# Decay attention in chunks of 128 tokens in place of 64, with one more level of halves

### What is the reference?

```python
def gla_chunked(q, k, v, log_a):
    ...
    def step(state, inp):
        qi, ki, vi, gi = inp
        b = jnp.cumsum(gi.astype(jnp.float32), axis=2)
        o_inter = jnp.einsum('bhtd,bhde->bhte', qi * jnp.exp(b), state)
        diff = b[:, :, :, None, :] - b[:, :, None, :, :]
        decay = jnp.exp(jnp.where(causal, diff, -jnp.inf))
        scores = jnp.einsum('bhtd,bhsd,bhtsd->bhts', qi, ki, decay)
        o_intra = jnp.einsum('bhts,bhse->bhte', scores, vi)
        b_last = b[:, :, -1:, :]
        k_dec = ki * jnp.exp(b_last - b)
        new_state = (jnp.exp(b_last[:, :, 0, :])[..., None] * state
                     + jnp.einsum('bhsd,bhse->bhde', k_dec, vi))
        return new_state, o_inter + o_intra
```

### Which lines change?

The chunk is 128 tokens, so 256 tokens are two chunks. There are seven levels of halves (64 to 1) and the diagonal. The eight value lines fill levels 0 to 3, two each; of the four index-query lines level 4 has two and levels 5 and 6 one each. Only the first chunk's keys are decayed to the chunk's end and turned (4 transposes in place of 8), there is one state for each head (copied, not chained), and only the second chunk's queries meet it: for each head one state product in place of three, and two products with the state in place of six.

```diff
--- before.py
+++ after.py
@@ -49,11 +49,12 @@
 
 DFF = 2816
 FT = DFF // P
-GH, GDK, GDV, CHUNK = 4, 128, 256, 64
+
+GH, GDK, GDV, CHUNK = 4, 128, 256, P
 LOWRANK, TAU = 16, 16.0
 SH = 8
 TOPK = min(256, SEQ // 4)
-HALVES = (32, 16, 8, 4, 2, 1)
+HALVES = (64, 32, 16, 8, 4, 2, 1)
 TAKEN = -3.0e38
 
 RAW = 3
@@ -290,8 +291,7 @@
 SCORES = [(f"layer{_l}", *j) for _l in range(DEPTH) for j in JOBS[_l]]
 SCORES += [("mixer", "alpha", i) for i in range(2)]
 SCORES += [("mixer", "level", n, t) for n in range(len(HALVES) + 1) for t in range(TILES)]
-SCORES += [("mixer", "kdt", t) for t in range(TILES)]
-SCORES += [("mixer", "state", h, c) for h in range(GH) for c in range(2)]
+SCORES += [("mixer", "kdt")] + [("mixer", "state", h) for h in range(GH)]
 SCORES += [("mixer", "dots", t, h) for t in range(TILES) for h in range(SH)]
 SCORES += [("mixer", "dsa", h, t) for h in range(SH) for t in range(TILES)]
 SCORE = {k: i for i, k in enumerate(SCORES)}
@@ -391,9 +391,9 @@
 LINE_READ[(_m, "ckv")] = ("ckv_raw", 1)
 RESULT_READ[(_m, "index_w")] = ("index_w_ready", 1)
 RESULT_READ[(_m, "rel")] = ("row_ready", 1)
+SCORE_READ[(_m, "kdt")] = ("kdt_ready", 1)
 for _t in range(TILES):
     SCORE_READ[(_m, "alpha", _t)] = ("alpha_used", 2 * _t + 2)
-    SCORE_READ[(_m, "kdt", _t)] = ("kdt_ready", _t + 1)
     for _n in range(len(HALVES) + 1):
         SCORE_READ[(_m, "level", _n, _t)] = ("level_used", TILES * _n + _t + 1)
     for _h in range(SH):
@@ -403,9 +403,7 @@
     LINE_READ[(_m, "gk", _n)] = ("gla_in", _n + 1)
     LINE_READ[(_m, "gq", _n)] = ("gla_in", GH + _n + 1)
     LINE_READ[(_m, "iq", _n)] = ("index_q_ready", _n + 1)
-    for _t in range(2):
-
-        SCORE_READ[(_m, "state", _n, _t)] = ("state_ready", 3 * _n + 3 - _t)
+    SCORE_READ[(_m, "state", _n)] = ("state_ready", _n + 1)
     for _t in range(2):
         RESULT_READ[(_m, "gla", _n, _t)] = ("squares_ready", SQUARES[(_m, "gla", _n)] + _t + 1)
 for _n in range(KT):
@@ -450,7 +448,7 @@
     _last[LINE_BANK[-1]] = LINE_READ[_k]
 
 
-LEVEL_FILLERS = [("gv", n) for n in range(8)] + [("iq", c) for c in range(4)]
+LEVEL_FILLERS = [[("gv", n), ("gv", n + 1)] for n in range(0, 8, 2)] + [[("iq", 0), ("iq", 1)], [("iq", 2)], [("iq", 3)]]
 
 DSA_FILLERS = [("ms", n) for n in range(KT)] + [("yg", n) for n in range(KT)]
 DSA_JOBS = [(h, t) for h in range(SH) for t in range(TILES)]
@@ -1128,9 +1126,11 @@
             act.activation(fall[:, :], fall[:, :], ACT.Exp).then_inc(risen, 1)
 
         rise(0)
-        act.activation(grown, decay.rearrange("p (g t) -> p g t", t=SEQ), ACT.Exp).then_inc(grown_ready, 1)
+
+        act.activation(grown[:, :, P:SEQ], decay.rearrange("p (g t) -> p g t", t=SEQ)[:, :, P:SEQ],
+                       ACT.Exp).then_inc(grown_ready, 1)
         for n in range(len(HALVES)):
-            for f in LEVEL_FILLERS[2 * n:2 * n + 2]:
+            for f in LEVEL_FILLERS[n]:
                 cut_to(UNIT[("mixer", *f)] + CUT - 1)
                 if f[0] == "gv":
                     pair, t = divmod(f[1], TILES)
@@ -1139,14 +1139,12 @@
                     bank = line_wait(("mixer", *f))
                     act.activation(gv[:, t, pair * GDV:(pair + 1) * GDV], bank[:, 0:GDV], ACT.Copy,
                                    scale=scale_t[:, t:t + 1]).then_inc(gv_ready, 1)
-                if f[1] % 2 == 0:
+                if f == LEVEL_FILLERS[n][0]:
                     rise(n + 1)
         cut_to(UNIT[("mixer", "gr", 0)] + CUT - 2)
-        for t in range(TILES):
-            s = SCORE[("mixer", "kdt", t)]
-            act.wait_ge(score_done, s + 1)
-            act.activation(fall[:, t * GH * P:(t + 1) * GH * P], score_bank[s % 2][:, :],
-                           ACT.Copy).then_inc(kdt_ready, 1)
+        s = SCORE[("mixer", "kdt")]
+        act.wait_ge(score_done, s + 1)
+        act.activation(fall[:, 0:GH * P], score_bank[s % 2][:, :], ACT.Copy).then_inc(kdt_ready, 1)
 
         def tanh_gr(m):
             cut_to(UNIT[("mixer", "gr", m)] + CUT - 1)
@@ -1820,9 +1818,8 @@
 
 
             if n == len(HALVES):
-                d, f = (x.rearrange("p (b t) -> p b t", t=CHUNK) for x in (decay, fall[:, :]))
-                dve.tensor_tensor(f, d[:, :, CHUNK - 1:CHUNK].to_broadcast([P, GH * SEQ // CHUNK, CHUNK]), d,
-                                  ALU.subtract).then_inc(fallen, 1)
+                d, f = (by_head(x)[:, :, 0:P] for x in (decay, fall[:, :]))
+                dve.tensor_tensor(f, d[:, :, P - 1:P].to_broadcast([P, GH, P]), d, ALU.subtract).then_inc(fallen, 1)
                 return
             half = HALVES[n]
             d, f = (x.rearrange("p (b s t) -> p b s t", s=2, t=half) for x in (decay, fall[:, :]))
@@ -1854,12 +1851,13 @@
                                   ALU.mult).then_inc(level_ready, 1)
             else:
                 dve.wait_ge(grown_ready, 1)
-                dve.tensor_tensor(by_head(gate_q[:, :]), gq, grown, ALU.mult)
-                dve.tensor_tensor(gate_k[:, :], gk, fall[:, :], ALU.mult).then_inc(level_ready, 1)
+                dve.tensor_tensor(by_head(gate_q[:, :])[:, :, P:SEQ], gq[:, :, P:SEQ], grown[:, :, P:SEQ], ALU.mult)
+                dve.tensor_tensor(by_head(gate_k[:, :])[:, :, 0:P], by_head(gk)[:, :, 0:P], by_head(fall[:, :])[:, :, 0:P],
+                                  ALU.mult).then_inc(level_ready, 1)
             if n < len(HALVES):
                 dve.wait_ge(level_ready, n + 1)
                 falls(n + 1)
-                for kind, c in LEVEL_FILLERS[2 * n:2 * n + 2]:
+                for kind, c in LEVEL_FILLERS[n]:
                     if kind == "iq":
                         scaled_line(("mixer", kind, c), index_q[:, c]).then_inc(index_q_ready, 1)
                     lo_after("mixer", kind, c)
@@ -1879,21 +1877,13 @@
             dve.scalar_tensor_tensor(gr[:, m], probs[:, m % 2, 0:SEQ], 1.0, gr[:, m], ALU.add,
                                      ALU.mult).then_inc(gates_ready, 1)
 
-        def head_states(g):
-
-            if g:
-                dve.wait_ge(gla_done, 2 * g)
-            for c in range(3):
-                s = SCORE[("mixer", "state", g, c % 2)]
-                dve.wait_ge(score_done, s + 1)
-                bank = score_bank[s % 2][:, c // 2 * GDV:c // 2 * GDV + GDV]
-                if c == 0:
-                    dve.tensor_copy(states[:, 0], bank).then_inc(state_ready, 1)
-                else:
-                    dve.wait_ge(state_ready, 3 * g + c)
-                    end = c * CHUNK + CHUNK - 1
-                    dve.scalar_tensor_tensor(states[:, c], states[:, c - 1], grown[:, g, end:end + 1], bank, ALU.mult,
-                                             ALU.add).then_inc(state_ready, 1)
+        def head_state(g):
+
+            if g >= 3:
+                dve.wait_ge(gla_done, 2 * (g - 2))
+            s = SCORE[("mixer", "state", g)]
+            dve.wait_ge(score_done, s + 1)
+            dve.tensor_copy(states[:, g % 3], score_bank[s % 2][:, 0:GDV]).then_inc(state_ready, 1)
 
         def head_gated(g):
             r = rstd_of(("mixer", "gla", g), SEQ)
@@ -1917,7 +1907,7 @@
         dve.wait_ge(level_ready, len(HALVES) + 1)
         for g in range(GH):
             gr_of(2 * g)
-            head_states(g)
+            head_state(g)
             gr_of(2 * g + 1)
             silu_gr(2 * g)
             silu_gr(2 * g + 1)
@@ -2419,7 +2409,7 @@
             ins.then_inc(line_done, 1)
 
         for n in range(len(HALVES) + 1):
-            for kind, c in LEVEL_FILLERS[2 * n:2 * n + 2]:
+            for kind, c in (LEVEL_FILLERS[n] if n < len(HALVES) else ()):
                 if kind == "gv":
                     line_by_token(("mixer", kind, c))
                 else:
@@ -2436,11 +2426,10 @@
                 ins.then_inc(score_done, 1)
         line(("mixer", "gr", 0), SEQ)
         pe.wait_ge(level_ready, len(HALVES) + 1)
-        for t in range(TILES):
-            bank = score_open(("mixer", "kdt", t))
-            for g in range(GH):
-                ins = pe.transpose(bank[:, g * P:(g + 1) * P], gate_k[:, g * SEQ + t * P:g * SEQ + (t + 1) * P], ident)
-            ins.then_inc(score_done, 1)
+        bank = score_open(("mixer", "kdt"))
+        for g in range(GH):
+            ins = pe.transpose(bank[:, g * P:(g + 1) * P], gate_k[:, g * SEQ:g * SEQ + P], ident)
+        ins.then_inc(score_done, 1)
         pe.wait_ge(gv_ready, 2 * GH)
 
         def head_mean_gla(g):
@@ -2449,16 +2438,10 @@
         for g in range(GH):
             if g:
                 line(("mixer", "gr", 2 * g), SEQ)
-            pe.wait_ge(kdt_ready, 2)
-            for c in (0, 2, 1):
-                if c < 2:
-                    bank = score_open(("mixer", "state", g, c))
-                rows = slice(c % 2 * CHUNK, (c % 2 + 1) * CHUNK)
-                at = (c // 2 * GH + g) * P
-                ins = pe.matmul(bank[:, c // 2 * GDV:c // 2 * GDV + GDV], fall[rows, at:at + P],
-                                gv[rows, c // 2, g * GDV:(g + 1) * GDV], start=True, stop=True)
```

(15 more changed lines are left out.)

### Where does the old version spend its time?

The page is one execution under the profiler, slowest core; times in us unless marked ns, Lnnn a source line. Parts: engine busy times, 40 slices in busy tenths (PEclk is TensorE's granted clock), DMA queues, the critical chain, the costliest instruction groups (busy, mean ns, idle before and its releaser), DMA issues.

```text
span 1167.6 us, 23037 instructions
## 1 busy us (share of the span) xinstructions
PE 1127.6 (97%) x9152; PEld 1101.9 (94%) x9152; DVE 839.9 (72%) x1884; ACT 601.9 (52%) x964; POOL 256.2 (22%) x214
## 2 busy tenths in 40 slices
PE   6999999999999999999999999999899999999996
PEld 6899999999999999999999999998899999999995
DVE  6964456879544787888766798587867887777666
ACT  6455545553555546544444553574454554444464
POOL 1046553200665714000000008300670000000000
PEclk9999999999999999999999999999999999999998
DMA  6454333354433444555455453325443545544551
GB/s 240 156 181 145 109 114 98 133 179 133 178 136 120 149 142 167 212 185 186 167 185 196 170 198 128 109 73 182 166 159 127 202 169 189 191 170 173 177 203 37
DMA packets 38634, 184.91 MB, mean 158 GB/s; under 512 B 12536, under 2 KB 14840, under 8 KB 19968
## 3 DMA queue, kind: packets, MB, share of 16 engines
q1 hardware_dynamic: 38528, 183.44, 45.0%
HBM read 182.36 MB, written 1.06 MB: 157 GB/s over the span
## 4 chain that ended last, share of the span: by engine, by line
PE 79%; DVE 13%; ACT 4%; issue 2%; DMA 1%; SPq 0%; DVEq 0%; ACTq 0%
PE line L2113 50%; PE result L2113 17%; DVE w_lo L1316 4%; PE line L2418 2%; PE turn L2262 1%; ACT w_hi L859 1%; PE score L2435 1%; PE result L2296 1%; PE score L2239 1%; PE stat L2296 1%; DMA raw<-in_weights 1%; PE score L2243 1%; DVE prod L1987 1%; ACT L872 1%; DVE root L1338 1%
## 5 line engine op out<-in xcount | busy, mean ns | idle before, releaser
L859 ACT ACTIVATE w_hi<-raw 128x2048 fp32r<-128x2048 f32 (+2 forms) x178 | 321.9, 1809 | 91.0 <-PE line L2113 35.9
L837 POOL TENSOR_TENSOR w_lo<-raw,w_hi 128x512 fp32r<-128x512 f32 x168 | 223.8, 1363 | 559.0 <-ACT w_hi L859 559.0
L1316 DVE TENSOR_TENSOR w_lo<-raw,w_hi 128x512 fp32r<-128x512 f32 (+2 forms) x544 | 336.8, 664 | 5.3 <-ACT w_hi L859 3.1
L2113 PE MATMUL line<-x_hi,w_hi 128*128 128x256 f32 (+1 forms) x1072 | 316.5, 295 | 12.4 <-DVE x_lo L1373 8.7
L2113 PE MATMUL line<-x_hi,w_lo 128*128 128x256 f32 (+1 forms) x1072 | 306.2, 286 | 0.0
L2113 PE MATMUL line<-x_lo,w_hi 128*128 128x256 f32 (+1 forms) x1072 | 305.8, 285 | 0.0
L2113 PEld LDWEIGHTS line<-x_hi,w_hi 128*128 128x128 f32 x1072 | 203.9, 190 | 20.7 <-issue 13.5
L2113 PEld LDWEIGHTS line<-x_lo,w_hi 128*128 128x128 f32 x1072 | 203.5, 190 | 1.0
L2113 PEld LDWEIGHTS line<-x_hi,w_lo 128*128 128x128 f32 x1072 | 204.2, 190 | 0.0
L2113 PE MATMUL line<-y_hi,w_hi 128*128 128x256 f32 (+1 forms) x680 | 199.9, 294 | 0.9 <-DVE prod L1647 0.3
L2113 PE MATMUL line<-y_hi,w_lo 128*128 128x256 f32 (+1 forms) x680 | 192.3, 283 | 0.0
(11 more groups left out here) (352 smaller groups left out, 2249.0 us busy)
## 6 DMA issues: line engine op xcount, KB each, us to landing
raw<-in_weights SPq DMA_DIRECT2D x145, 1024.0 KB, 4.8
raw<-in_weights SPq DMA_DIRECT2D x32, 704.0 KB, 4.0
rel_raw<-in_rpb SPq DMA_DIRECT2D x64, 24.0 KB, 4.8
h<-in_tokens SPq DMA_DIRECT2D x2, 544.0 KB, 6.1
raw<-in_weights SPq DMA_DIRECT2D x2, 512.0 KB, 5.8
rbias<-bias_by_distance SPq DMA_DIRECT2D x8, 128.0 KB, 5.2
out<-wide SPq DMA_DIRECT2D x4, 256.0 KB, 2.6
consts<-in_consts SPq DMA_DIRECT2D x1, 896.0 KB, 6.9
```

What stands on the lines that cost most here:

```text
L837: pool.tensor_tensor(w_lo[:, u % CUT, at], raw[:, u % RAW, at], w_hi[:, u % CUT, at].bitcast(F32), ALU.subtract).then_inc(lo_pool, 1)
L859: act.activation(w_hi[:, v % CUT, first:n], raw[:, v % RAW, first:n], ACT.Copy).then_inc(hi_cut, 1)
L1316: dve.tensor_tensor(w_lo[:, u % CUT, at], raw[:, u % RAW, at], w_hi[:, u % CUT, at].bitcast(F32), ALU.subtract).then_inc(lo_cut, 1)
L2113: ins = pe.matmul(bank[:, 0:n], stay, move[:, first + k, 0:n], start=(k, m) == (0, 0), stop=(k, m) == (depth - 1, 2))
```

### How long did it take before?

| | us |
|---|---|
| time, median of 3 runs | 1170.2 (1168.37 to 1170.37) |
| the profiled execution's own time | 1169.4 |
| its span | 1167.6 |
| PE busy in the span | 1127.6 (97%) |
| DVE busy | 839.9 (72%) |
| ACT busy | 601.9 (52%) |
| POOL busy | 256.2 (22%) |

### Did it help?

The kernel needs nearly the same time, 0.21% more.

The changed kernel took 1172.47 us (median of 15 runs, 1170.99 to 1175.32) against 1170.2 us before (15 runs as well, 1168.37 to 1172.0): a ratio of 1.0021, 95% interval 1.0014 to 1.0028, so 2.3 us more. The profiled execution of the changed kernel took 1171.79 us, with a span of 1169.7 us and a granted clock of 0.992.

The account below looks back on a forecast made before the run. TensorE was taken to bound the levels of halves, ScalarE's table-load loop (10.83 us a head) the heads from the second on; 1.0 us net gain against a 1.5 us wait gave about +0.5 us: 1170.7 us, range 1168.0 to 1173.2.

Parts of the forecast that it names:

- about 1 us saved on balance: Ahead of ScalarE's head loop: 2.9 us removed against 1.9 us for one added level, a net gain of 1.0 us.
- a new wait: TensorE at the last level, one filler (2.94 us) against VectorE's operations (2.7 to 7 us): 1.5 us, within 0.5 to 3.
- What is added: On the path through the levels: 1.9 us for one level's passes, and 1.5 us of TensorE waiting for the last level.
- The sum: Net gain of 1.0 us on the path against a 1.5 us wait at the last level: about +0.5 us.
- the level's sixteen passes: TensorE's score products for the one added level of halves, on the path: 1.9 us more.
- What is removed: Ahead of ScalarE's loop: a key copy, two thirds of heads 0 and 1's state products and head 0's products with states; 2.9 us.
- the state products of heads 0 and 1: On TensorE ahead of ScalarE's loop: two thirds of them removed, 2 x 0.73 us of 1.10, so 1.46 us.
- The later heads' saving: Some 4 us saved on TensorE, plus VectorE's saving, falls beside ScalarE's 10.83 us loop and should turn into waits.
- The rival: ScalarE's loop starts and turns earlier, TensorE's roughly 5 us net comes through: 1165 us; chance of over 0.2% faster 0.17.

### Why was the prediction nearly right, and what it mis-sized?

The prediction was 1170.7 us, half a microsecond over the kernel before, from about 1 us saved on balance and 1.5 us of a new wait; the time was 1172.47 us, 2.3 us over that kernel. It lies inside the stated range (1168.0 to 1173.2), just past the line of 0.2%: slower by more than that had a chance of 0.22, a difference within it 0.61.

**Main cause.** The kernel became slower because TensorE now waits 1.9 us for the operands of the last level of halves. The last two levels have one filler line each ahead of them (2.84 us) in place of two, and in that time VectorE's work for a level is slowed by GpSimd, which makes the weights' rests beside it: VectorE's half-size subtractions took 1.66 us in place of 0.69. From the operands of the last level but one (723.3 us) to those of the last (730.3) VectorE needed 6.9 us; TensorE was through with the scores between and the filler after 5.1. With GpSimd filling those rests with zeros in place of subtracting, which leaves the products with the rests of two lines out of the result, VectorE needed 4.2 us: the subtractions took 0.69 to 0.70 us, the wait was gone, and the kernel took 1168.69 us, 0.14% less than before (ratio 0.9986, interval 0.9976 to 0.9996). With one more line put ahead of the last level and nothing else changed it took 1170.65 us, level with the kernel before. In the traces of these two kernels the branch is 1.02 and 0.13 us shorter than before, where the changed kernel's is 1.16 us longer. The other 1.1 us of its 2.3 us stay open (below).

The Trainium skill, SBUF — State Buffer, section "Who interferes with whom", says that a VectorE instruction with two SBUF inputs contends with a GpSimd instruction that reads SBUF, not with one that only writes it. The traces agree on both halves: 1.66 us beside the subtractions, 0.69 us beside the filling.

**What is added: right in kind, too small.** The sum had 1.9 us for the level's sixteen passes and 1.5 us for the wait, 3.4 us in all. The trace shows 4.0 us up to the end of the diagonal: 1.78 for the passes, 1.9 for the wait, and 0.26 more in the last level and diagonal batch (4.04 us in place of 3.78), which the sum did not have. The level added by itself to the kernel before gave 4.27 us in the trace and 1174.37 us. The wait's estimate spanned VectorE's operations from 0.68 to 1.78 us each and set them against the filler alone (2.94 us); the trace shows that in the level that counts two of the four took 1.66 us, a third 1.44 and the fourth 0.68, and that the time they have is the filler and the scores ahead of it.

**What is removed: right in the sum, by luck in part.** The sum counted only what lies ahead of ScalarE's loop, 2.9 us. The trace gave 2.84 us, and the kernel with one state and without the added level 2.80 us (it leaves the scores between the halves of a chunk out of the result, and took 1165.97 us). Two terms made up for one another: the state products of heads 0 and 1 saved 1.06 us (1.10 and 1.06 before, 0.67 and 0.43 after) where the sum had 1.46, and the three lines around them ran 0.45 us shorter in all (3.04, 2.90 and 3.05 before, 2.84, 2.85 and 2.85 after), which the sum did not have.

**The later heads' saving is lost: right.** ScalarE's loop, from one table load through the root, the normalisation on VectorE, the rounding, a weight cut and the second table load to the next head, turned every 10.83 us before and 10.82 us after. TensorE, which needs less than that for a head, waited 4.0 us for the squares of this loop where it had waited 0.2 us. Eight state products added to heads 2 and 3, 3.4 us of TensorE's time, left the time at 1171.98 us. The rival, in which the whole saving on TensorE comes through and the time is 1165 us, did not occur.

**What the sum did not have.** With these terms the branch is 1.16 us longer, not 2.3. About 1.1 us of the median lies elsewhere. Runs with an equal clock of 0.995 or 0.996 differ by 1.3 to 1.6 us; but a third of the changed kernel's runs had a lower clock (0.990) and took over 1174 us. In the profiled execution TensorE ran at half clock twice behind a wait, at 780 and at 842 us. The new waits for ScalarE may make that more frequent: half clock behind that wait stands in three of the five traces that have the 4.0 us, and in none of the three that have less. Against it as the only cause stands that the kernel with the eight state products more, whose wait is down to 1.3 us, had a run at 0.991 and 1175.23 us, and that the kernel with one state and no added level, which has the 4.0 us, had none below 0.994 in four. None of the five runs at 0.990 was traced. It stays open.

### What carries over to other kernels?

A level, a chunk or a state taken off one engine is worth only what lies ahead of the next engine that sets the pace; here 2.84 us came through of an estimated 6.8 (two thirds of four heads' state products at 1.10 us and of eight products with states at 0.62 us, and a copy of 0.6 us), because a loop of table loads and small operations on ScalarE and VectorE ruled the later heads. When filler work is spread over more steps, the step with the least filler decides: compare the time it gives with the other engine's work as the trace shows it *in that stretch*, here with GpSimd busy beside VectorE, not with the median length. If it is too short, moving one independent line ahead of it can win the wait back (here 1.8 us of the median; 1.3 us in the branch, because a new wait of 0.7 us came behind it).

### What did the runs show of the hardware?

TensorE's clock fell to half (0.50, that is 1.2 GHz in place of 2.4) for 3 to 4 us behind stretches with little work, in places that differ from trace to trace. The windows of the kernel before at 660 us, with a few small products, and at 663, and of the changed kernel at 777 and 840 us, in waits of 2.3 and 2.8 us, and behind them at 782 and 843, show it (window, length, busy us and count of PE, PEld, DVE, ACT, POOL, then the granted clock, DMA share, GB/s):

```profile
660.00:661.00 1.00, 1.00 (x4) 0.09 (x2) 0.69 (x4) 0.00 (x0) 0.00 (x0) 1.00 0.06 8
...
663.00:664.00 1.00, 1.00 (x7) 1.00 (x6) 0.00 (x0) 0.63 (x1) 0.00 (x0) 0.50 0.98 410
```

```profile
777.00:778.00 1.00, 0.00 (x0) 0.00 (x0) 0.85 (x3) 0.62 (x3) 0.00 (x0) 1.00 0.00 0
...
782.00:783.00 1.00, 1.00 (x7) 1.00 (x7) 0.93 (x3) 0.93 (x1) 0.00 (x0) 0.50 0.98 418
...
840.00:841.00 1.00, 0.00 (x0) 0.00 (x0) 0.93 (x3) 0.00 (x0) 0.77 (x1) 1.00 0.00 0
...
843.00:844.00 1.00, 1.00 (x5) 0.82 (x5) 0.20 (x2) 1.00 (x1) 0.00 (x0) 0.50 1.01 426
```

In the first place a line of 24 passes took 4.55 us in place of 3.04, so 1.5 us; it occurred in four of the eight traces, and the code there is the same in all. In the place at 842 us the lag of the changed kernel behind the kernel before grew from 0.7 to 2.0 us; it occurred in every trace but that of before. A difference of one or two microseconds between two single traces of this kernel can therefore be the clock alone, and a comparison needs the branch measured from a common mark, or many runs. The Trainium skill, TensorE: Matmul & The Clock Gate, section "Part 1: The HAM clock gate", says that at a kernel's start the same kernel sees a different number of slow products from run to run. No run here shows that of the start; in the middle of the kernel the traces show the like, with the first place slow in four of eight.

GpSimd pays for the meeting as well: its four subtractions of a unit took 5.92 us at 723.18, beside VectorE's two-input work, and 5.01 us at 745.79, with little of it.
